# A decoder layer with expert retrieval: dots dealt out between stages, and another order of tile 0's front

**Trace summary.** One profiled execution on the slowest core, in us unless ns is written; L12 is line 12 of the kernel. 1 busy time (PEld: TensorE's weight loads), 2 busy tenths in 40 slices (PEclk: granted clock), 3 DMA queues, 4 the chain that ended last, 5 costly groups with the idle time before them and its releaser, 6 DMA issues.

```text
span 3804.6 us, 38663 instructions
## 1 busy us (share of the span) xinstructions
PE 2589.0 (68%) x11488; PEld 1426.0 (37%) x11488; DVE 2268.2 (60%) x5446; ACT 799.6 (21%) x2035; POOL 2300.8 (60%) x2068
## 2 busy tenths in 40 slices
PE   7446665878753877876655888765576777775755
PEld 6425343545431533443223544432243333332421
DVE  2573467455787456557976556568854444444683
ACT  1111311232111123231112133211112221221111
POOL 0254554565555667677775665656666776767675
PEclk8778877989876988988777989887777888877777
DMA  5488797978987999899998987999999999999998
GB/s 218 154 299 331 282 360 260 371 291 294 367 295 252 353 410 342 318 386 410 382 382 297 406 311 283 363 355 362 374 353 370 348 359 351 366 315 347 411 385 323
DMA packets 368615, 1278.40 MB, mean 336 GB/s; under 512 B 59308, under 2 KB 77910, under 8 KB 353048
## 3 DMA queue, kind: packets, MB, share of 16 engines
q0 software_dynamic: 297216, 1082.26, 75.7%
q1 hardware_dynamic: 62324, 168.67, 11.7%
q10 hardware_dynamic: 8868, 25.00, 2.0%
HBM read 1262.31 MB, written 13.48 MB: 335 GB/s over the span
## 4 chain that ended last, share of the span: by engine, by line
DVE 39%; PE 23%; issue 13%; another core or an unknown queue 9%; DMA 9%; ACT 5%; POOL 2%; SPq 0%; DVEq 0%; ACTq 0%; POOLq 0%
DVE u_ring L1563 17%; PE acc L873 7%; DMA u_ring<-in_expert_u,pick_cur 6%; PE front L572 5%; PE front L751 3%; DVE si_u L1440 3%; DVE sv L1439 2%; DVE work L1440 2%; DVE work L1439 2%; ACT diag L1125 2%; PE front L721 1%; DVE work L1484 1%; DVE work L1486 1%; POOL u_ring L1680 1%
## 5 line engine op out<-in xcount | busy, mean ns | idle before, releaser
L1680 POOL DMA_INDIRECT v_ring<-in_expert_v,pick_cur x1024 | 1153.1, 1126 | 828.0 <-PE acc L873 503.7
L873 PE MATMUL acc<-v_ring,diag 128*64 128x512 f32 x4096 | 1197.5, 728 | 607.4 <-ACT diag L1125 522.9
L1680 POOL DMA_INDIRECT u_ring<-in_expert_u,pick_cur x1024 | 1132.0, 1105 | 642.9 <-issue 293.1
L1563 DVE CUSTOM_DVE_ANT_0 u_ring<-u_ring,xn_cur 128x1024 f32<-128x1024 f32 x1024 | 1206.0, 1223 | 260.9 <-DMA u_ring<-in_expert_u,pick_cur 228.4
L873 PEld LDWEIGHTS acc<-v_ring,diag 128*64 128x64 f32 x4096 | 355.6, 167 | 1323.7 <-issue 770.8
L1118 ACT ACTIVATE gelu<-dots 128x4 f32<-128x4 f32 x256 | 52.7, 206 | 1739.3 <-DVE dots L1563 1546.1
L572 PE MATMUL front<-work,w_ring 128*128 128x256 f32 (+4 forms) x1520 | 312.6, 347 | 46.9 <-DVE mo L1432 16.4
L572 PE MATMUL front<-mo,w_ring 128*128 128x256 f32 (+4 forms) x1520 | 307.9, 342 | 18.2 <-issue 17.4
L1125 ACT ACTIVATE diag<-ident,wgt 128x64 f32<-128x64 f32 x1024 | 269.2, 334 | 110.0 <-issue 52.1
L572 PEld LDWEIGHTS front<-work,w_ring 128*128 128x128 f32 (+1 forms) x1520 | 254.3, 205 | 101.4 <-issue 47.1
L572 PEld LDWEIGHTS front<-mo,w_ring 128*128 128x128 f32 (+1 forms) x1520 | 256.7, 204 | 47.9 <-issue 26.0
(11 more groups left out here) (257 smaller groups left out, 2423.2 us busy)
## 6 DMA issues: line engine op xcount, KB each, us to landing
w_ring<-in_w_pieces SPq DMA_DIRECT2D x110, 1024.0 KB
u_ring<-in_expert_u,pick_cur POOLq DMA_INDIRECT x1024
v_ring<-in_expert_v,pick_cur POOLq DMA_INDIRECT x1024
v_ring<-in_w_pieces SPq DMA_DIRECT2D x10, 1024.0 KB, 11.2
x_t<-in_x_prompt SPq DMA_DIRECT2D x16, 512.0 KB
work<-in_cache_ckv SPq DMA_DIRECT2D x64, 128.0 KB
xn_cur<-scratch ACTq DMA_DIRECT2D x14, 512.0 KB
w_ring<-in_w_pieces SPq DMA_DIRECT2D x6, 768.0 KB
```

What stands on the lines that cost most here:

```text
L873: last = nc.tensor.matmul(acc[rows, half, :], diag[:, s % RING, :], v_ring[:, s % RING, half * 512:half * 512 + 512], start=(s < 2), stop= ...
L1563: v.tensor_tensor_reduce(u_ring[:, slot, :], u_ring[:, slot, :], xn2_cur[:, block_of(r), :], 1.0, 0.0, ALU.mult, ALU.add, dots[:, g * G + ...
L1680: pool.indirect_dma_start(ring[:, slot, :], None, a[table][0], bass.IndirectOffsetOnAxis(ap=pick, axis=0)).then_inc(loaded[slot], 16)
```

**Timings so far.**

- median of 3 runs: 3825.49 us (3822.29 to 3828.53)
- the profiled execution's own time: 3806.39 us
- its span: 3804.6 us
- busy: TensorE / VectorE / ScalarE / GpSimd: 68% / 60% / 21% / 60% of the span
- mean granted TensorE clock: 0.815 of full speed
- moved by DMA: 1278.40 MB, mean 336 GB/s
- chain that ended last: VectorE 39%, TensorE 23%, issue 13%, DMA 9%

**Computes.**

```python
def peer_block(x, w_query, sub_keys, expert_u, expert_v):
    q = (x @ w_query).reshape(t, PEER_HEADS, 2, PEER_DK // 2)        # 8 heads
    s = jnp.einsum('thcd,ckd->thck', q, sub_keys)
    sv, si = lax.top_k(s, 16)
    cand = (sv[:, :, 0, :, None] + sv[:, :, 1, None, :]).reshape(t, 8, 256)
    ...
    top_s, pos = lax.top_k(cand, 16)
    experts = jnp.take_along_axis(cidx, pos, axis=-1)                # (t, 8, 16)
    g = jax.nn.softmax(top_s, axis=-1)
    u, v = expert_u[experts], expert_v[experts]                      # rows of 1024 floats
    a = jax.nn.gelu(jnp.einsum('td,thkd->thk', x, u), approximate=False)
    return jnp.einsum('thk,thkd->td', g * a, v)
...
xn = rmsnorm(xp, g_mix_norm)
q_lat, q_rope, ckv, kr, z, z_b = project(xn, ...)     # w_in: latents, z_in, z_c (gate), z_b (conv)
o_lat = prompt_attention(q_lat, q_rope, ckv, kr)      # 4 heads, causal, blocks of 128
xp = xp + mix_out(o_lat, short_conv(z), z_b, ...)     # group norms, then @ w_o
xp = xp + peer_prompt(rmsnorm(xp, g_ffn_norm), ...)
```

**Patch.** VectorE deals the four dots of the next group out: one share before the present group is weighed, and one after each stage. Stages in which VectorE waits for ScalarE are split there in two (norm and scale, latent_norm and latent_scale, head and probs, mix_norm and mix_scale, ffn_norm and ffn_scale), so that a share of dots can lie between. ScalarE makes the next group's gelu after its stages in every group. All units project the latent columns first, then z_in, the gate and conv.

Tile 0's front has stages of its own: four heads in one pass; the convolution's half of the mixed rows normed and projected while the heads run; the unscaled rows turned and projected to queries, with the scale applied to the key scores; its first part has one query head instead of two; ScalarE loads tables ahead, and DMA places the rows that VectorE copied.

```diff
@@ -51,8 +51,8 @@
 
 
 PW = 256
-IN_COLS = [(704 + 256 * k, 256) for k in range(4)] + [(0, 256), (256, 256), (512, 192)] + [(1728 + 256 * k, 256) for k in range(2)]
-Z_IN, Z_GATE, LATENT, CONV = 0, 2, 4, 7
+IN_COLS = [(0, 256), (256, 256), (512, 192)] + [(704 + 256 * k, 256) for k in range(4)] + [(1728 + 256 * k, 256) for k in range(2)]
+LATENT, Z_IN, Z_GATE, CONV = 0, 3, 5, 7
 OUT_COLS = [(256 * k, 256) for k in range(4)]
 QUERY_COLS = [(256 * k, 256) for k in range(PH)]
 WR = 2
...
@@ -93,7 +93,7 @@
 
 def parts_of(u):
 
-    return [(0, 2), (2, 4), (4, 8)] if u == 0 else [(0, 4), (4, 8)]
+    return [(0, 1), (1, 2), (2, 4), (4, 8)] if u == 0 else [(0, 4), (4, 8)]
 
 
 SELECTS = [(u, part, i) for u in range(len(UNITS)) for part in range(len(parts_of(u))) for i in range(len(UNITS[u]))]
...
@@ -120,18 +120,20 @@
 def project_stages(u):
 
     n = len(UNITS[u])
-    return ([(name, i) for i in range(n) for name in ("norm", "turn")] + [("z_in", k) for k in range(2)] + [("z_gate", k) for k in range(2)]
-            + [("latent", k) for k in range(3)] + [("conv", 0), ("latent_norm", 0), ("conv", 1)] + [("kv_rows", i) for i in range(n)])
+    return ([(name, i) for i in range(n) for name in ("norm", "scale", "turn")] + [("latent", k) for k in range(3)] + [("z_in", 0), ("latent_norm", 0), ("z_in", 1)]
+            + [("z_gate", k) for k in range(2)] + [("conv", 0), ("latent_scale", 0), ("conv", 1)] + [("kv_rows", i) for i in range(n)])
 
 
 def mix_stages(u):
 
+    if u == 0:
+        return [(name, 0) for name in ("q_proj", "q_latent", "first_heads", "attn", "first_mix", "first_ffn", "ffn_turn")]
     stages = []
     for i in range(len(UNITS[u])):
         stages += [("q_proj", i), ("q_latent", i)]
-        stages += [("pages", n) for n in range(SB * QUARTERS + QUARTERS)] if u == SAMPLE else [("head", (i, h)) for h in range(H + 1)]
-        stages += [("attn", i), ("mix_norm", i)]
-    return stages + [("mix_out", k) for k in range(N_OUT)] + [(name, i) for i in range(len(UNITS[u])) for name in ("ffn_norm", "ffn_turn")]
+        stages += [("pages", n) for n in range(SB * QUARTERS + QUARTERS)] if u == SAMPLE else [(name, (i, h)) for h in range(H + 1) for name in ("head", "probs")][:-1]
+        stages += [("attn", i), ("mix_norm", i), ("mix_scale", i)]
+    return stages + [("mix_out", k) for k in range(N_OUT)] + [(name, i) for i in range(len(UNITS[u])) for name in ("ffn_norm", "ffn_scale", "ffn_turn")]
 
 
 def pick_stages(u, part):
...
@@ -206,6 +208,12 @@
                   (126, 180, of_unit(4, front_of(4) + rest_of(4))),
                   (180, 250, of_unit(SAMPLE, front_of(SAMPLE) + rest_of(SAMPLE) + [("sample_picks", 0)]))])
 LAST = TILES - 1
+
+
+def shares(n, k):
+
+    cuts = [(n * i + k) // (k + 1) for i in range(k + 2)]
+    return list(zip(cuts[:-1], cuts[1:]))
 
 
 def has_pages(stages):
...
@@ -721,6 +728,44 @@
                         last = nc.tensor.matmul(F[4][:, c * P:(c + 1) * P], ckv_rows[:, j, c * P:(c + 1) * P],
                                                 W[1][:, j * P:(j + 1) * P], start=(j == 0), stop=(j == f))
                 last.then_inc(on.pv_made, 1)
+
+            def first_heads():
+
+                pe.wait_ge(on.qlat_kept, 1)
+                pe.wait_ge(on.q_roped, 1)
+                for h in range(H):
+                    dst = F[0][:, h * P:(h + 1) * P]
+                    for c in range(2):
+                        nc.tensor.matmul(dst, q_lat[:, c, h, :], ckvT[:, c, 0:P], start=(c == 0), stop=False)
+                    last = nc.tensor.matmul(dst, q_ro[:, h, :], krT[:, 0:P], start=False, stop=True)
+                last.then_inc(on.scores_made, H)
+                pe.wait_ge(on.held_squared, 1)
+                nc.tensor.matmul(F[1][:, :], ones[:], W[3][:, 0:512], start=True, stop=True).then_inc(on.held_summed, 1)
+                pe.wait_ge(on.probs_made, H)
+                for h in range(H):
+                    last = nc.tensor.transpose(F[2][:, h * P:(h + 1) * P], W[0][:, h * P:(h + 1) * P], ident[:])
+                last.then_inc(on.probs_turned_a, H)
+                pe.wait_ge(on.probs_kept_a, H)
+                for c in range(2):
+                    for h in range(H):
+                        last = nc.tensor.matmul(F[3 + c][:, h * P:(h + 1) * P], ckv_rows[:, 0, c * P:(c + 1) * P], W[1][:, h * P:(h + 1) * P],
+                                                start=True, stop=True)
+                last.then_inc(on.pv_made, H)
+
+            def first_mix():
+
+                pe.wait_ge(on.mix_squared, 1)
+                nc.tensor.matmul(F[0][:, :], ones[:], W[0][:, 0:512], start=True, stop=True).then_inc(on.mix_summed, 1)
+                pieces = [weights(0, N_IN + j) for j in range(N_OUT)]
+                pe.wait_ge(on.held_normed, 1)
+                for j in range(N_OUT):
+                    for k in range(4, DC):
+                        nc.tensor.matmul(F[1 + j][:, 0:256], W[2][:, k * P:(k + 1) * P], pieces[j][:, k, :], start=(k == 4), stop=False)
+                pe.wait_ge(on.mix_normed, 1)
+                for j in range(N_OUT):
+                    for k in range(4):
+                        last = nc.tensor.matmul(F[1 + j][:, 0:256], W[2][:, k * P:(k + 1) * P], pieces[j][:, k, :], start=False, stop=(k == 3))
+                    last.then_inc(on.w_used, 1)
 
             def attn_out(u, i):
                 T = rows_of(u)
...
@@ -994,6 +1043,31 @@
                 own(nc.scalar.activation(dst, ms, ACT.Ln))
                 return nc.scalar.activation(dst, dst, ACT.Exp, scale=-0.5)
 
+            def table_ready(col, what):
+
+                nc.scalar.activation(small_col(col), ones[:, 0:1], what)
+
+            def first_heads(own):
+
+                act.wait_ge(on.max_made, H)
+                for h in range(H):
+                    keys = W[0][:, h * P:(h + 1) * P]
+                    last = nc.scalar.activation(keys, keys, ACT.Exp, bias=small_col(C_GM + h), scale=SCALE, accum_out=small_col(C_PL + h))
+                last.then_inc(on.exp_made, H)
+                act.wait_ge(on.held_ms, 1)
+                rsqrt_start(own, W[3][:, 0:512], W[3][:, 512:1024]).then_inc(on.held_rs, 1)
+                act.wait_ge(on.pv_made, H)
+                for c in range(2):
+                    last = nc.scalar.copy(o_lat[:, c * 512:(c + 1) * 512], F[3 + c][:, :])
+                last.then_inc(on.olat_kept, H)
+
+            def place_xn2():
+
+                act.wait_ge(on.xn2_scaled, 1)
+                for i in range(2):
+                    for j in range(2):
+                        act.dma_start(xn2_cur[i * HB:(i + 1) * HB, j, :], xn2_next[j * HB:(j + 1) * HB, :]).then_inc(on.xn2_placed, 16)
+
             def stage(own, u, name, n):
                 T, rows = width(u), rows_of(u)
                 if name == "norm":
...
@@ -1101,7 +1186,11 @@
                         act.wait_ge(on.key_scores_made, u * PH + n)
                         after(act, on.top_keys_done, u * PH + n - 1)
                         cols = len(UNITS[u]) * 2 * KEYS
-                        nc.scalar.copy(W[2][0:rows, 0:cols], F[1][0:rows, 0:cols]).then_inc(on.key_scores_kept, 1)
+                        if u == 0:
+                            act.wait_ge(on.xn2_scaled, 1)
+                            nc.scalar.activation(W[2][:, 0:cols], F[1][:, 0:cols], ACT.Copy, scale=small_col(C_Y2)).then_inc(on.key_scores_kept, 1)
+                        else:
+                            nc.scalar.copy(W[2][0:rows, 0:cols], F[1][0:rows, 0:cols]).then_inc(on.key_scores_kept, 1)
                     if n < PH:
                         act.wait_ge(on.w_used, u * PIECES + N_IN + N_OUT + n + 1)
                         nc.scalar.copy(query_T[:, 0:2 * T], F[0][:, 0:2 * T]).then_inc(on.pq_kept, 1)
...
@@ -1159,26 +1248,24 @@
 
             def tile(it):
                 for g, stages in enumerate(PLAN[it]):
-                    late = has_pages(stages)
-                    if g and not late and g + 1 < GROUPS:
-                        gelu_group(it, g + 1)
-                    if g == GROUPS - 2 and not late and it < LAST:
-                        load_xn2(it + 1)
                     if g:
                         diag_group(it, g)
                     for s in stages:
                         stage(own, *s)
-                    if g and late and g + 1 < GROUPS:
+                    if g and g + 1 < GROUPS:
                         gelu_group(it, g + 1)
-                    if g == GROUPS - 2 and late and it < LAST:
+                    if g == GROUPS - 2 and it < LAST:
                         load_xn2(it + 1)
                     if g == X1_GROUP:
                         load_x1(it)
 
             own = Own(act, on.act_own, 0)
             act.wait_ge(on.consts_ready, 9 * 16)
+            table_ready(60, ACT.Ln)
             for name, n in front_of(0):
                 stage(own, 0, name, n)
+                if name == "query" and n == 0:
+                    place_xn2()
             gelu_group(0, 0)
```

(181 more changed lines are left out.)

9 lines of the change are left out of this document (4 added, 5 removed).

**Estimate beforehand.** Before tile 0's first picks the front's chain bounds the kernel, afterwards the gathers' transfers and VectorE's order of work. 3825 us less 29 (front) and 80 (steady part) gives near 3715 us, range 3630 to 3795.

**After the run.** Run time went up by 0.79%.

The changed kernel took 3836.54 us (median of 33 runs, 3805.05 to 3863.64) against 3805.16 us for the kernel before (33 runs, 3772.57 to 3829.98). The ratio is 1.0079, 95% interval 1.0058 to 1.0100: slower by about 30 us. The 3825 us that the prediction started from is the median of three of these 33 runs; with the other runs it is 20 us lower. Single executions of either kernel scatter by up to some 0.8% about the median, so a difference of a few microseconds between two profiles says little; the profiled executions have spans of 3804.6 us before and 3830.9 us after.

A forecast was written before the change was run, and what follows sets the result against it.

The forecast's parts named there:

- The front: Tile 0 before its first gathers: shorter heads, norm, projection and last stretch save 39 us, 10 given back, 29 us net.
- last stretch: Tile 0's query heads and selection up to the first gathers: one query head, scale moved, cuts about 18 of 48 us.
- The dealing: Steady part: dots in VectorE's waits for ScalarE free ring slots sooner, 80 of near 200 us idle transfer time back.
- The rival that it named: Later gelu and last dots delay weights, diagonals and v slots, 0.6 us in each of 256 groups: 3870 us; slower 0.08.

**Why the prediction was wrong.**

- **Main cause of the slowdown.** The change projects the latent columns first in every unit, so the rotary key is made earlier, but the loads of its cos and sin tables stayed behind the unit's seventh weight piece. VectorE stood 78 us at that product in five units (11.7 to 19.4 us each) and made no dots, and in four of the five GpSimd issued no gather for 13.5 to 15.9 us. With only these loads moved ahead of the first piece the kernel took 0.9946 of the time before instead of 1.0079: 1.33% of 3805 us, about 51 us, by the two intervals uncertain by some 15. The prediction left this step out. It followed the compute order of the change and not the order in which SyncE asks for loads, though the new order of columns stood in the diff.
- **The front: right in its net, partly by luck.** The prediction added up 39 us, from four heads in one pass (6), half of the norm (7) and of the projection (8) done under waits, and a last stretch with one query head less (18), and gave 10 back for work moved into the busy part: a net 29. The first gather came 32 us sooner (162.4 to 130.3 us), not 39. Heads up to the next projection went from 17.4 us to about 15 instead of 11, the norm from 15.7 to 9.8, the remaining output projection from 16.29 to 7.2. The last stretch came to 29 us, where the forecast had 30, but it had been 41 and not 48: the prediction took a gather at 169.3 us for the first one, which was at 162.4. With the table loads early and the dealing undone (all four dots at a group's start again), so with the new front, the new column order and the split stages alone, the kernel took 0.9929 of the time before, some 27 us less. No run has the front alone, so what it gave back later is not shown by itself.
- **The dealing: wrong.** The prediction held that dots put into VectorE's waits for ScalarE would give 80 us of idle transfer time back. With the table loads early, the kernel with dots dealt took 0.9946 of the time before, and the one with all four dots at a group's start 0.9929: no gain. The failed step is that a landed u row without its dot was what idled the transfers. VectorE's waits for ScalarE inside the stages fell by 157 us, from 312 to 155, which is more than the two that the prediction counted on add up to, 75.6 and 61.1 us (the second largest was in fact another, 61.8 us in the selection). Yet the DMA share from 165 to 3700 us stayed at 0.92. In the kernel before, with four dots at a group's start, GpSimd waited 502 us for v slots, which TensorE frees, and only 177 for u slots. With dots dealt out it waited 513 us for u slots and 175 for v slots, 688 us together against 684 with the dealing undone. And ScalarE's gelu now follows its stages, so VectorE stood 135 us before its weighings against 16. What would fill the transfers stays open.
- **The sum.** By these ratios the 30 us of loss are some 27 us won by the front with the column order and the split stages, some 6 lost by the dealing, which is within the noise, and some 51 lost by the late tables, against the forecast of 29 and 80 won.
- **The rival that it named,** a loss of 0.6 us in each of 256 groups since gelu, weights and v slots come later, had the right wait and nearly its size: 87 to 119 us more before the weighings are 0.34 to 0.46 us in each group. But little of this reached the kernel's time, which the dealing lengthened by 0.17 to 0.36% (6 to 14 us) and not by 154.
- **Left open.** Whether the dealing costs anything, and whether it would gain with the gelu ahead of ScalarE's stages. The latter can't be had by moving the gelu alone: it needs all of the group's dots, the last of which now follow VectorE's stages, and these wait for the ScalarE stages that would stand behind the gelu.

**What to carry to other kernels.**

When work is moved ahead, look for every load that it reads and where that load stands in its queue: a small table behind weight pieces that wait for ring places comes as late as those pieces. A new row in the list of waits is a suspect and not yet a cause. Two rows were new for VectorE here, 93 us for the gelu and 78 for the tables; taking away the smaller one was worth 1.33%, while undoing the dealing, which removed most of the larger one, was worth 0.17 to 0.36%. And before spreading one engine's work over its waits, see which buffer the next engine in fact waits for: here the wait moved to another buffer of the same in-order queue, and nothing was gained.

**What the runs showed of the hardware that was not expected.**

The two tables are 64 KB each for a unit of two tiles, and still VectorE went on only 9.2 us after the second was asked for (1276.33 to 1285.49 us) in the middle of the gathers' traffic; in the other four units of the changed kernel it took 5.9 to 9.2 us. The single DMA packets of that trace show where the time went in this case. The 1024 KB weight piece asked for ahead of the tables, at 1275.44, moved from 1278.9 to 1282.8 us, and the packets of both tables from 1282.7 to 1284.7. So the small loads needed 2.0 us, and stood behind the large one for most of the rest. In the unit near 662 us the packets of both overlapped (663.0 to 667.6 and 665.9 to 667.9), so the order is not strict.
